# A layer with two token mixers on eight cores: first unit rearranged with filler matmuls, weights of unit 2 loaded by kind, output weights issued one unit later, one output tile ahead of the last norm sums

## The chip, the cores and the metric

The kernel runs on the 8 cores of one Trainium2 chip. Each core takes one of the 8 batch entries, with no exchange between cores. The metric is the device time of the slowest core in microseconds (us). Before the change it is 966.92 us, the median of 3 runs (966.31 to 967.08).

## The reference

Per batch entry, x is 4096 rows by 1024 columns in float32. One RMS norm feeds one input projection of 1024 by 6144, whose columns fall into six kinds of 1024. Two mixers follow, each with a SiLU gate; one output projection of 2048 by 1024, a residual add and a final RMS norm end it.

```
xn = rms_norm(h, ln_g)
proj = xn @ w_in            # splits: b_gate, c_gate, x_conv, g_conv, x_lru, g_lru
y_conv = b_gate * causal_conv3(c_gate * x_conv)
y_conv = headwise_rms_norm(y_conv, 8, conv_out_g) * silu(g_conv)
u = causal_conv4(x_lru) + conv_b
r, i = sigmoid(blockdiag(w_a) u + b_a), sigmoid(blockdiag(w_i) u + b_i)
a = exp(8 * r * log_sigmoid(lam));  h_t = a_t h_{t-1} + sqrt(1 - a_t^2) (i_t u_t)
y_lru = headwise_rms_norm(h_t, 16, lru_out_g) * silu(g_lru)
h = h + concat(y_conv, y_lru) @ w_out
out = rms_norm(h, final_g)
```

## The kernel before, in words

**Units.** The rows are cut into 4 blocks of 1024 positions, and each block into 8 units of 128 channels: 32 units (`NU`), numbered u. A unit multiplies the normed, transposed rows (`xnT`) with its six kinds of weights: X (recurrent input), XC (conv input), GL and GC (gates), CC and BB (conv gates). Each kind has two halves of 512 positions, and `proj(h, u, q)` makes the q-th of the twelve: 8 matmuls of 128x512 into one of four PSUM banks. The order of the twelve stands in a table, `ORDER0` for unit 0. A bank is taken again four projections later, after its reader is done.

**Row tiles.** The rows are also cut into 32 tiles of 128 rows (g). Tiles 0 to 7, which unit 0 needs at once, go this way: a load into Y (`load_x`), a sum of squares on ScalarE (`square_row`), the reciprocal root there by Ln and Exp (`rstd_in`), the normed tile on VectorE (`mk_xn`), eight 128x128 transposes on TensorE (`transposes`), and a copy to `xnT` by VectorE (`put_xT`) or, for tiles 4 and 5, by ScalarE (`copy_xT`). `proj_first(h, t)` makes the part of kind X that belongs to tile t alone. Later tiles take the root on GpSimd (`stat_in`, `pow_in`) and are transposed by a DMA that SyncE issues (`transpose_x`).

**Output.** Out tile g is made by `out_half(h, g, i)`: 16 matmuls of 128x512 over the 16 chunks of `wout`. It starts in unit 9 with tile 0, after three projections of that unit, one tile for each unit from then on. The first `out_half` waits for all eight pieces of `wout` (`d_wo`). After the last unit (u = 32 = `NU`) only output work is left. `norm_conv` and `norm_lru` make the head sums of squares for the norms of the unit before.

**Queues.** The engines run in program order and meet through semaphores. GpSimd issues the loads that cast float32 to bfloat16: `cast_kind` (one kind, 128x1024), `cast_w(h, u)` (all six kinds of unit u, 128x6144, into `wbuf[u % 2]`, which waits for the last BB of unit u - 2) and `load_wout(h, q)` (one eighth of the output weights). SyncE issues the row loads, the transposes and the stores. The kinds X, XC, GL, GC and CC of unit 0 are loaded in float32 and cast by VectorE (`cast_first`).

The lines to keep in mind, of GpSimd's loop:

```
save_a(h, u)
cast_w(h, u + 2)
if u < 8:
    load_wout(h, u)
save_h(h, u)
```

Of the kernel before, what the change touches and what calls it, by code (L numbers as in the profile page):

```python
# [20 lines left out]
PC = 18  # L21
LN_HALF = math.log(0.5)
# [8 lines left out]
          ("GL", 1), ("GC", 1), ("CC", 0), ("CC", 1), ("BB", 0), ("BB", 1))  # L31
# [4 lines left out]
FIRST = ("X", "XC", "GL", "GC", "CC")  # L36

# [4 lines left out]
def build_program(NM=4):  # L42
# [96 lines left out]
    v_W = sem("v_W")  # L139
    d_wk = [[sem("d_wk%d%s" % (u, k)) for k in KINDS] for u in range(2)]  # L140
    d_wo = [sem("d_wo%d" % i) for i in range(8)]
# [66 lines left out]
    for u in range(NU + 9):  # L208
        if out_of(u) is not None:
            aux.append(("O", 2 * out_of(u)))  # L210
        if 1 <= u <= NU:
# [3 lines left out]
        if out_of(u) is not None:  # L215
# [90 lines left out]
    def sp_program(h):  # L306
        h.dma_start(out=g_row, in_=lng_d).then_inc(d_lng, 16)
        load_x(h, 0)
        load_w(h, "X")
        for g in (1, 2, 3):  # L310
            load_x(h, g)
        load_w(h, "XC")
        for g in (4, 5, 6, 7):
            load_x(h, g)
        for kind in ("GL", "GC", "CC"):
            load_w(h, kind)
        h.dma_start(out=ones[:], in_=ones_d).then_inc(d_nrm, 16)
# [18 lines left out]
        h.dma_start(out=out_d[LAST * 128:, H:], in_=last_p[:, H:]).then_inc(d_end, 16)  # L336
# [65 lines left out]
    def pool_program(h):  # L402
        h.memset(one_row, 1.0).then_inc(p_one, 1)
        h.memset(mhalf[:], -0.5).then_inc(p_ini, 1)
        h.memset(epsb[:], EPS).then_inc(p_ini, 1)
        h.memset(oneb[:], 1.0).then_inc(p_ini, 1)
        h.memset(lnhb[:], LN_HALF).then_inc(p_ini, 1)
        h.memset(HC[:], 0.0).then_inc(p_ini, 1)
        h.memset(HL[:], 0.0).then_inc(p_ini, 1)
        h.memset(HS[:], 0.0).then_inc(p_ini, 1)  # L410
        h.memset(gw[:], 0.0).then_inc(p_gw, 1)
        h.wait_ge(p_ini, NINI)
        halo_x(h, 0)
        halo_a(h, 0)
        h.wait_ge(d_ws[FIRST.index("GL")], 16)
        h.dma_start(out=gw_in, in_=gw_d.rearrange("p (g e) -> p g e", e=64)).then_inc(d_gw, 16)
        cast_kind(h, 0, 5)
        for k in (0, 1, 4, 2, 3, 5):
            cast_kind(h, 1, k)
        for u in range(NU + 9):  # L420
            if 1 <= u < NU:
                halo_x(h, u)
            if u < NU:
                save_x(h, u)
            if u == 0:
                pow_in(h, 8)
# [12 lines left out]


    def proj(h, u, q):
# [4 lines left out]
        if kind == "X" and m == 0:  # L446
            h.wait_ge(*xt_done(5))
# [21 lines left out]
    def proj_first(h, t):  # L469
# [108 lines left out]

    def pe_program(h):
# [10 lines left out]
        for u in range(NU + 9):  # L590
# [47 lines left out]
            if u == NU:  # L638
                out_half(h, NG - 8, 0, "early")
# [53 lines left out]
    def rstd_in(h, g):  # L693
# [5 lines left out]
        h.wait_ge(a_LI, g + 1)  # L699
# [130 lines left out]
    def end_act(h):  # L830
# [9 lines left out]
        h.activation(out=junk[:, half(1)], in_=last_x[:, half(1)], func=AF.Square, accum_out=st[:, 1:2]).then_inc(a_last, 1)  # L840
        h.wait_ge(a_last, 3)
        h.activation(out=st[:, 0:1], in_=st[:, 1:2], func=AF.Ln, scale=1.0 / D, bias=st[:, 3:4]).then_inc(a_last, 1)
        h.wait_ge(a_last, 4)
        h.activation(out=st[:, 2:3], in_=st[:, 0:1], func=AF.Exp, scale=-0.5).then_inc(a_last, 1)
        h.wait_ge(a_last, 5)
        h.wait_ge(v_last, 1)
        h.activation(out=last_p[:, half(0)], in_=last_p[:, half(0)], func=AF.Copy, scale=st[:, 2:3]).then_inc(a_end, 1)
        h.wait_ge(a_end, 1)
        h.dma_start(out=out_d[LAST * 128:, 0:H], in_=last_p[:, half(0)]).then_inc(d_end, 16)

    def act_program(h):
# [14 lines left out]
        copy_xT(h, 4)  # L866
        copy_xT(h, 5)
        h.wait_ge(v_par, 3)
        for u in range(NU + 9):
# [27 lines left out]
            if u == 0:  # L897
# [15 lines left out]
                square_row(h, "in", 9)
                mult(h, u)
# [201 lines left out]
    def end_product(h, i):  # L1116

        buf, sr, so, n = xr_of(LAST - 3)
        h.wait_ge(so, 16 * n)
        h.wait_ge(v_O, 2 * LAST + i + 1)  # L1120
        h.tensor_tensor(out=last_p[:, half(i)], in0=last_x[:, half(i)], in1=fgb[:, half(i)], op=ALU.mult).then_inc(v_last, 1)

    def end_dve(h):
        end_product(h, 1)
        h.wait_ge(v_last, 2)
        h.wait_ge(a_last, 5)
        h.tensor_scalar(out=last_p[:, half(1)], in0=last_p[:, half(1)], scalar1=st_o[LAST % 2][:, 2:3], scalar2=None,
# [22 lines left out]
    def dve_program(h):  # L1150
# [26 lines left out]
        for u in range(NU + 9):  # L1177
# [22 lines left out]
            if u == 0:  # L1200
# [5 lines left out]
                spread_exchanged(h)  # L1206
# [114 lines left out]
```

## Time and profile before

| | |
|---|---|
| median of 3 runs | 966.92 us |
| profiled execution, its own time | 966.73 us |
| its span on the slowest core (core 5) | 965.6 us |
| spans of the 8 cores | 963.1 to 965.6 us |
| TensorE busy | 945.4 us, 98% |
| VectorE, ScalarE, GpSimd busy | 790.8, 821.2, 151.9 us |
| granted TensorE clock, mean of core 5 | 0.996 |

Busy times say which engine is full; the idle stretches of that engine, and the stretches in which its granted clock is below 1, say where time is lost. Times in the rows count from the start of the span of core 5.

### The profile page before, as it was taken

To read this page: it belongs to the slowest core of one execution; us is meant where nothing else is said; L and a number is where in the kernel's file an instruction comes from. 1 tells how busy PE (TensorE), PEld (TensorE's weight loads), DVE (VectorE), ACT (ScalarE), POOL (GpSimd) and SP (SyncE) were. 2 spreads that over 40 slices of the span, in tenths; PEclk is the share of its full clock that TensorE was granted. 3 is DMA by queue.
4 is the path that set the end of the run, shared out by engine and by line. 5 is a ranking of instruction groups with operands and counts; after the bars stand their busy time and mean duration, and the time that the engine had idled before them with its cause. 6 is when DMAs were issued, how large, how long until landed. Compare 5 with 4: busy or idle time off the path is not lost.

```text
span 965.6 us, 16923 instructions; the slowest of 8 cores (963.1 to 965.6 us)
## 1 busy us (share of the span) xinstructions
PE 945.4 (98%) x4656; PEld 420.3 (44%) x4656; DVE 790.8 (82%) x849; ACT 821.2 (85%) x1173; POOL 151.9 (16%) x274
## 2 busy tenths in 40 slices
PE   5999999999999999999999999999999999999997
PEld 3544444444444444444444444444444444444443
DVE  4799999998888888888888898888787787788544
ACT  5799999999988988988988988988888988888522
POOL 1222222221111112221112211111000001100000
PEclk9999999999999999999999999999999999999999
DMA  8888877787545566455566555655334555330342
GB/s 256 166 153 151 135 131 134 132 150 143 100 111 118 106 135 138 106 110 119 105 134 140 107 109 119 104 113 120 71 79 81 99 110 109 76 79 18 96 171 109
DMA packets 47467, 114.51 MB, mean 119 GB/s; under 512 B 28177, under 2 KB 28305, under 8 KB 43538
## 3 DMA queue, kind: packets, MB, share of 16 engines
q0 software_dynamic: 6624, 53.48, 34.8%
q1 hardware_dynamic: 40322, 59.59, 22.0%
q8 instruction: 42, 0.69, 0.3%
q14 instruction: 47, 0.39, 0.1%
q10 hardware_dynamic: 432, 0.37, 0.1%
HBM read 143.83 MB, written 16.78 MB: 166 GB/s over the span
## 4 chain that ended last, share of the span: by engine, by line
PE 94%; ACT 2%; DMA 1%; DVE 1%; issue 1%; SPq 0%; POOL 0%; ACTq 0%; DVEq 0%; POOLq 0%
PE ps L465 67%; PE ps L575 22%; PE ps L512 1%; DMA Y<-x 1%; PE ps L524 1%; PE ps L515 1%; PE ps L540 1%; ACT cS L691 0%; PE ps L544 0%; SPq L267 0%; PE ps L529 0%; DVE l L1059 0%; POOL sti L362 0%; ACT xnT L704 0%; PE ps L478 0%
## 5 line engine op out<-in xcount | busy, mean ns | idle before, releaser
L465 PE MATMUL ps<-xnT,wbuf 128*128 128x512 bf16 x3056 | 682.6, 380 | 0.8 <-ACT l L724 0.5
L465 PEld LDWEIGHTS ps<-xnT,wbuf 128*128 128x128 bf16 x3056 | 295.3, 98 | 370.0 <-issue 22.6
L575 PE MATMUL ps<-wout,Y 128*128 128x512 bf16 x1024 | 230.5, 381 | 0.3 <-ACT cA L813 0.3
L575 PEld LDWEIGHTS ps<-wout,Y 128*128 128x128 bf16 x1024 | 100.5, 98 | 122.4 <-issue 2.9
L967 DVE SCALAR_TENSOR_TENSOR l<-l,PAR,l 128x1024 f32<-128x1024 f32 x96 | 123.2, 1283 | 11.9 <-ACT l L724 3.0
L1002 DVE SCALAR_TENSOR_TENSOR cB<-cA,PAR,cB 128x1024 f32<-128x1024 f32 x64 | 82.1, 1283 | 6.6 <-POOL cA L389 3.4
L367 POOL TENSOR_TENSOR sto<-sto,mhalf 128x1 f32<-128x1 f32 x31 | 30.5, 984 | 356.1 <-DVE sto L1077 356.1
L1105 DVE TENSOR_TENSOR xr<-ps,xr 128x512 f32<-128x512 f32 x56 | 38.3, 687 | 52.7 <-PE ps L575 52.7
L1059 DVE TENSOR_TENSOR_SCAN l<-l,HS 128x1024 f32<-128x1024 f32 x32 | 75.2, 2351 | 7.5 <-DVE l L1051 7.5
L746 ACT ACTIVATE cSG<-ps 128x512 f32<-128x512 f32 x64 | 37.8, 591 | 34.1 <-PE ps L465 33.8
L1045 DVE SCALAR_TENSOR_TENSOR l<-l,l 128x1024 f32<-128x1024 f32 x32 | 39.2, 1224 | 31.1 <-ACT l L761 31.1
L813 ACT ACTIVATE cA<-ps,epsb 128x512 f32<-128x512 f32 x64 | 40.5, 687 | 16.3 <-PE ps L524 16.3
L753 ACT ACTIVATE l<-ps,PAR 128x512 f32<-128x512 f32 x64 | 44.6, 698 | 8.9 <-PE ps L512 6.9
L691 ACT ACTIVATE cS<-xin 128x1024 bf16<-128x1024 f32 x28 | 30.4, 1084 | 24.0 <-DVE xin L1105 24.0
L691 ACT ACTIVATE cS<-xr 128x1024 bf16<-128x1024 f32 x27 | 28.5, 1057 | 25.9 <-DVE xr L1105 25.9
L362 POOL TENSOR_TENSOR sti<-sti,mhalf 128x1 f32<-128x1 f32 x24 | 28.7, 1198 | 118.9 <-DVE sti L1071 118.9
L400 POOL COPY HS<-l 128x1 f32<-128x1 f32 x32 | 19.7, 615 | 174.1 <-DVE l L1059 174.1
L724 ACT ACTIVATE l<-ps,PAR 128x512 f32<-128x512 f32 x64 | 46.5, 783 | 0.0
L1051 DVE TENSOR_TENSOR l<-l 128x1024 f32<-128x1024 f32 x32 | 39.2, 1226 | 8.2 <-ACT l L773 7.5
L1008 DVE TENSOR_TENSOR cB<-ps,cB 128x512 f32<-128x512 f32 x64 | 41.2, 686 | 3.2
L740 ACT ACT_TABLE_LOAD x32 | 41.1, 1283 | 1.9 <-PE ps L465 1.4
L988 DVE TENSOR_TENSOR cA<-ps,cB 128x512 f32<-128x512 f32 x64 | 41.8, 684 | 1.0 <-PE ps L465 0.9
(104 smaller groups left out, 1143.0 us busy)
## 6 DMA issues: line engine op xcount, KB each, us to landing
wbuf<-w_in_r POOLq DMA_DIRECT2D x30, 1536.0 KB, 14.6
xin<-x SPq DMA_DIRECT2D x28, 512.0 KB, 5.3
xr<-x SPq DMA_DIRECT2D x28, 512.0 KB, 14.1
out<-xr SPq DMA_DIRECT2D x27, 512.0 KB, 2.7
Y<-x SPq DMA_DIRECT2D x8, 512.0 KB, 11.4
wout<-w_out_r POOLq DMA_DIRECT2D x8, 512.0 KB, 15.7
l<-w_in_r SPq DMA_DIRECT2D x4, 512.0 KB, 13.8
out<-xin SPq DMA_DIRECT2D x4, 512.0 KB, 2.7
```

Source lines behind the costliest of these rows:

```text
L465: last = h.matmul(b, lhsT=wbuf[s][:, kk, k, :], rhs=xnT[m % 2][:, k, half(i)], start=(k == 0), stop=(k == NK - 1))
L575: last = h.matmul(bank[b], lhsT=y_block(m, t, c), rhs=wout[:, c, half(i)], start=(c == 0), stop=(c == 15))
L691: h.activation(out=junk, in_=buf, func=AF.Square, accum_out=acc[:, 0:1]).then_inc(a_SQ, 1)
L724: h.activation(out=l2[u % 2][:, half(i)], in_=pbank(u, "X", i), func=AF.Identity, scale=PW(j, P_LW + 3), bias=PW(j, P_LB)).then_inc(a_U, 1)
L740: h.activation(out=l5[u % 2][:, half(i)], in_=pbank(u, "GL", i), func=AF.Silu).then_inc(a_SL, 1)
L753: h.activation(out=l3[:, half(i)], in_=bank[abank("R", n)], func=AF.Tanh, scale=0.5, bias=PW(u % 8, P_BAH)).then_inc(a_TR, 1)
L813: h.activation(out=cA[:, half(i)], in_=bank[abank("NC", n)], func=AF.Ln, scale=1.0 / 128, bias=epsb[:]).then_inc(a_LC, 1)
L967: h.scalar_tensor_tensor(out=b[:], in0=l1[:, 3 - k:TS + 3 - k], scalar=PW(j, P_LW + 3 - k), in1=b[:], op0=ALU.mult, op1=ALU.add).then_inc( ...
L988: h.tensor_tensor(out=cA[:, 2 + i * H:2 + (i + 1) * H], in0=pbank(u, "CC", i), in1=cB[:, half(i)], op=ALU.mult).then_inc(v_CX, 1)
L1002: h.scalar_tensor_tensor(out=cB[:], in0=cA[:, 2 - k:TS + 2 - k], scalar=PW(j, P_CW + 2 - k), in1=cB[:], op0=ALU.mult, op1=ALU.add).then_in ...
L1008: h.tensor_tensor(out=cB[:, half(i)], in0=pbank(u, "BB", i), in1=cB[:, half(i)], op=ALU.mult).then_inc(v_Y, 1)
L1059: h.tensor_tensor_scan(out=l2[u % 2][:], data0=l3[:], data1=l4[:], initial=HS[:, j:j + 1], op0=ALU.mult, op1=ALU.add).then_inc(v_H, 1)
```

## The change

Eight edits, on all five engines:

1. GpSimd: `load_wout` runs in units 1 to 8 with piece u - 1, where it ran in units 0 to 7 with piece u.
2. GpSimd: the weights of unit 2 are loaded by kind, each after the second projection of that kind of unit 0 (`cast_second`), where one load came after all twelve.
3. SyncE: in each unit the row load for tile u + 10 is issued ahead of the transpose of tile u + 8.
4. TensorE, unit 0: projection 1 (XC, first half) goes ahead of the transposes of tile 4, the order of tiles 5 to 7 changes, and 26 filler matmuls of 128x128 (`keep_warm`) are put between. `ORDER0` has both halves of CC ahead of the second GL and GC, and the gate matmuls come after projection 7 where they came after 9.
5. Unit 0, other engines: the roots of tiles 5 and 6 move from ScalarE to GpSimd, the cast of GL from VectorE to ScalarE, the xnT copies of tiles 4 and 6 swap engines, and VectorE and ScalarE follow the new order.
6. u = 32: both halves of out tile 23 go ahead of the first part of tile 24 and the norm sums of unit 31; the second half stood behind them. The PSUM banks are dealt out in the new order, and VectorE adds both halves first.
7. Last tile: its second half is made as two quarters of 256 columns, each added and squared by itself.
8. Last tile: ScalarE scales 384 columns and VectorE 640 (`CUT`), where each scaled 512.

```
-          ("GL", 1), ("GC", 1), ("CC", 0), ("CC", 1), ("BB", 0), ("BB", 1))
+          ("CC", 0), ("CC", 1), ("GL", 1), ("GC", 1), ("BB", 0), ("BB", 1))
...
         for u in range(NU + 9):
+            load_x(h, u + 10)
             transpose_x(h, u + 8)
-            load_x(h, u + 10)
...
+    def cast_second(h, kind):
+
+        k = KINDS.index(kind)
+        h.wait_ge(e_proj[kind], 2)
+        h.dma_start(out=wbuf[0][:, k, :, :].rearrange("p k e -> p (k e)"),
+                    in_=win_d[2, :, k * 1024:(k + 1) * 1024]).then_inc(d_w2[k], 16)
...
         halo_a(h, 0)
+        pow_in(h, 5)
+        pow_in(h, 6)
         h.wait_ge(d_ws[FIRST.index("GL")], 16)
...
+            if u == 0:
+                cast_second(h, "X")
+                save_x(h, u)
+                cast_second(h, "XC")
+                cast_second(h, "CC")
+                pow_in(h, 8)
+                save_a(h, u)
+                cast_second(h, "GL")
+                cast_second(h, "GC")
+                cast_second(h, "BB")
+                pow_in(h, 9)
+                save_h(h, u)
+                continue
...
                 cast_w(h, u + 2)
-                if u < 8:
-                    load_wout(h, u)
+                if 1 <= u <= 8:
+                    load_wout(h, u - 1)
                 save_h(h, u)
...
+    def keep_warm(h, n):
+
+        for _ in range(n):
+            h.matmul(bank[2][:, 0:128], lhsT=idb[:], rhs=idb[:], start=True, stop=True)
...
+    def out_quarter(h, q):
+
+        m, t = divmod(LAST, 8)
+        if q == 2:
+            b = aux_free(h, "O", 2 * LAST + 1)
+        else:
+            b = abank("O", 2 * LAST - 2)
+            h.wait_ge(v_O, 2 * LAST - 1)
+        for c in range(16):
+            last = h.matmul(bank[b][:, 0:256], lhsT=y_block(m, t, c), rhs=wout[:, c, q * 256:(q + 1) * 256],
+                            start=(c == 0), stop=(c == 15))
+        last.then_inc(e_O, 1)
...
             if u == 0:
+                proj(h, u, 1)
                 transposes(h, 4)
-                proj(h, u, 1)
+                keep_warm(h, 8)
                 transposes(h, 5)
+                proj_first(h, 4)
+                keep_warm(h, 12)
+                proj_first(h, 5)
                 transposes(h, 6)
-                proj_first(h, 4)
-                proj_first(h, 5)
+                keep_warm(h, 6)
                 transposes(h, 7)
...
             if u == NU:
+                out_half(h, out_of(u), 1)
                 out_half(h, NG - 8, 0, "early")
...
-        for g in (4, 5, 6):
-            mk_xn(h, g)
-        cast_first(h, "GL")
+        mk_xn(h, 4)
+        stat_in(h, 5)
+        mk_xn(h, 5)
+        stat_in(h, 6)
+        put_xT(h, 4)
+        mk_xn(h, 6)
         mk_xn(h, 7)
-        put_xT(h, 6)
         put_xT(h, 7)
...
             if out_of(u) is not None:
                 add_out(h, out_of(u), 0)
+            if u == NU:
+                add_out(h, out_of(u), 1)
```

What follows shows the order of instructions at three places. L numbers are lines of the respective kernel.

GpSimd's queue before, from the end of unit 7 to the end of unit 8: wbuf1 receives the weights of unit 9 and wbuf0 those of unit 10; HS takes the last state of a unit's scan and so marks the unit's end.

```order
L352 DMA wbuf1<-w_in_r 128x6144
L357 DMA wout<-w_out_r 128x2048
L400 COPY HS<-l2_1 128x1
L375 COPY l1<-HL 128x3
L381 COPY HL<-l1 128x3
L362 TENSOR_TENSOR sti1<-sti1,mhalf 128x1
L389 COPY cA<-HC 128x2
L395 COPY HC<-cA 128x2
L352 DMA wbuf0<-w_in_r 128x6144
L400 COPY HS<-l2_0 128x1
```

The same stretch of GpSimd's queue in the changed kernel.

```order
L375 DMA wbuf1<-w_in_r 128x6144
L380 DMA wout<-w_out_r 128x2048
L423 COPY HS<-l2_1 128x1
L398 COPY l1<-HL 128x3
L404 COPY HL<-l1 128x3
L385 TENSOR_TENSOR sti1<-sti1,mhalf 128x1
L412 COPY cA<-HC 128x2
L418 COPY HC<-cA 128x2
L375 DMA wbuf0<-w_in_r 128x6144
L380 DMA wout<-w_out_r 128x2048
L423 COPY HS<-l2_0 128x1
```

The load in unit 7 was the last piece of the output weights and is now the last but one; the last now stands in unit 8, behind the weight load of unit 10.

TensorE's queue before, from the transposes of tile 4 in unit 0 to its gate matmuls: idb and xn are transposes, 128x128 into ps from xnT is `proj_first`, 128x512 a projection, gw a gate.

```order
L551 MATMUL ps<-idb,xn 128x128 x8
L465 MATMUL ps<-xnT,wbuf 128x512 x8
L551 MATMUL ps<-idb,xn 128x128 x16
L478 MATMUL ps<-xnT,wbuf 128x128 x16
L551 MATMUL ps<-idb,xn 128x128 x8
L465 MATMUL ps<-xnT,wbuf 128x512 x8
L478 MATMUL ps<-xnT,wbuf 128x128 x16
L465 MATMUL ps<-xnT,wbuf 128x512 x48
L515 MATMUL ps<-lUH,gw 128x512 x4
```

The same stretch of TensorE's queue in the changed kernel; L522 are the fillers.

```order
L501 MATMUL ps<-xnT,wbuf 128x512 x8
L592 MATMUL ps<-idb,xn 128x128 x8
L522 MATMUL ps<-idb 128x128 x8
L592 MATMUL ps<-idb,xn 128x128 x8
L514 MATMUL ps<-xnT,wbuf 128x128 x8
L522 MATMUL ps<-idb 128x128 x12
L514 MATMUL ps<-xnT,wbuf 128x128 x8
L592 MATMUL ps<-idb,xn 128x128 x8
L522 MATMUL ps<-idb 128x128 x6
L592 MATMUL ps<-idb,xn 128x128 x8
L501 MATMUL ps<-xnT,wbuf 128x512 x8
L514 MATMUL ps<-xnT,wbuf 128x128 x16
```

The wide projection moved ahead of tile 4, tiles 5 and 6 are interleaved with fillers, and behind the last row stand 32 wide matmuls ahead of the gates where 48 stood.

TensorE's queue before, at its end, from the last gate matmuls of unit 31: cFO and lUH with ones are the norm sums of unit 31.

```order
L512 MATMUL ps<-lUH,gwx 64x512 x2
L465 MATMUL ps<-xnT,wbuf 128x512 x40
L575 MATMUL ps<-wout,Y 128x512 x30
L524 MATMUL ps<-cFO,ones 64x512 x4
L540 MATMUL ps<-lUH,ones 64x512 x4
L575 MATMUL ps<-wout,Y 128x512 x258
```

The end of TensorE's queue in the changed kernel.

```order
L553 MATMUL ps<-lUH,gwx 64x512 x2
L501 MATMUL ps<-xnT,wbuf 128x512 x40
L616 MATMUL ps<-wout,Y 128x512 x46
L565 MATMUL ps<-cFO,ones 64x512 x4
L581 MATMUL ps<-lUH,ones 64x512 x4
L616 MATMUL ps<-wout,Y 128x512 x226
L629 MATMUL ps<-wout,Y 128x256 x32
```

Sixteen output matmuls moved from behind the norm sums to ahead of them, and the last sixteen became 32 of half the width.

## Rows read from the trace of the kernel before

**Rows 1.** The page, part 1: busy us, share of the span, instructions.

```profile
PE 945.4 (98%) x4656; PEld 420.3 (44%) x4656; DVE 790.8 (82%) x849; ACT 821.2 (85%) x1173; POOL 151.9 (16%) x274
```

**Rows 2.** Waits of TensorE, whole span: total us, times, longest us.

```profile
PE ps L551 <- DVE xn L1092: 8.5, 3, 5.0
...
PE ps L540 <- ACT lUH L803: 0.6, 1, 0.6
...
PE ps L465 <- ACT l L724: 0.5, 1, 0.5
...
PE ps L465 <- DVE cB L1008: 0.4, 1, 0.4
```

**Rows 3.** Timeline of GpSimd, ends of units 7 and 8: start us, us, instruction.

```profile
205.41 0.57 POOL L352 DMA_DIRECT2D wbuf<-w_in_r  x1 [3.85 <-PE ps L465]
205.97 0.54 POOL L357 DMA_DIRECT2D wout<-w_out_r  x1
...
227.85 0.58 POOL L352 DMA_DIRECT2D wbuf<-w_in_r  x1 [3.85 <-PE ps L465]
```

**Rows 4.** Landings: the eight of wout; issue at 227.85; the row loads.

```profile
DMA to landing us min/median/max: 15.4/15.7/16.0
...
wbuf<-w_in_r POOLq DMA_DIRECT2D x1, 1536.0 KB, 14.4
...
xin<-x SPq DMA_DIRECT2D x28, 512.0 KB, 5.3
```

**Rows 5.** Timeline of TensorE, end of unit 8 and start of unit 9.

```profile
221.97 10.52 PE L465 MATMUL ps<-xnT,wbuf 128*128 128x512 bf16 x48
232.32 3.62 PE L575 MATMUL ps<-wout,Y 128*128 128x512 bf16 x16
```

**Rows 6.** Stretches: busy us of each engine, granted clock, DMA share, GB/s.

```profile
902.00:907.00 5.00, 4.69 (x16) 1.83 (x15) 0.90 (x1) 4.09 (x6) 0.00 (x0) 0.66 0.00 0
22.00:26.00 4.00, 3.94 (x18) 1.89 (x19) 2.80 (x3) 3.54 (x11) 0.84 (x2) 0.57 1.02 307
```

**Rows 7.** Timeline of TensorE after the last unit; brackets: idle time before.

```profile
900.18 0.64 PE L524 MATMUL ps<-cFO,ones 64*64 64x512 bf16 x4 [0.52 <-DVE cFO L1014]
...
902.39 57.53 PE L575 MATMUL ps<-wout,Y 128*128 128x512 bf16 x258 [0.31 <-ACT cA L813]
```

**Rows 8.** Timelines of VectorE and ScalarE, the tail, and one wide add.

```profile
900.55 1.22 DVE L1020 TENSOR_TENSOR cSG<-cB,cSG 128x1024 f32<-128x1024 f32 x1
...
960.03 0.69 DVE L1105 TENSOR_TENSOR xr<-ps,xr 128x512 f32<-128x512 f32 x1 [1.12 <-PE ps L575]
...
960.81 0.63 ACT L840 ACTIVATE cS<-xr 128x512 bf16<-128x512 f32 x1 [1.45 <-DVE xr L1105]
...
962.37 0.72 ACT L847 ACTIVATE xin<-xin,sto 128x512 f32<-128x512 f32 x1
```

**Rows 9.** Timelines of TensorE and GpSimd in unit 0.

```profile
22.07 0.84 PE L551 MATMUL ps<-idb,xn 128*128 128x128 bf16 x8 [1.27 <-DVE xn L1092]
22.70 3.37 PE L465 MATMUL ps<-xnT,wbuf 128*128 128x512 bf16 x8
...
30.67 1.06 PE L478 MATMUL ps<-xnT,wbuf 128*128 128x128 bf16 x16
...
44.03 1.60 POOL L362 TENSOR_TENSOR sti<-sti,mhalf 128x1 f32<-128x1 f32 x1 [10.36 <-DVE sti L1071]
49.62 0.55 POOL L362 TENSOR_TENSOR sti<-sti,mhalf 128x1 f32<-128x1 f32 x1 [4.00 <-DVE sti L1071]
```

**Rows 10.** SyncE's transpose in unit 7, and the landings of all 24.

```profile
198.99 1.22 SPq L279 DMA_TRANSPOSE xnT<-xn  x1
...
DMA to landing us min/median/max: 3.0/3.5/4.1
```

**Rows 11.** Timeline of VectorE, normed tiles 5 and 7.

```profile
22.71 1.28 DVE L1092 SCALAR_TENSOR_TENSOR xn<-Y,sti,lng 128x1024 bf16<-128x1024 f32 x1 [0.80 <-ACT sti L700]
...
26.63 1.29 DVE L1092 SCALAR_TENSOR_TENSOR xn<-Y,sti,lng 128x1024 bf16<-128x1024 f32 x1 [0.25 <-PE ps L551]
```

More of the change, by code:

```diff
@@ L21 @@
 PC = 18
+CUT = 384
 LN_HALF = math.log(0.5)
@@ L36 @@
 FIRST = ("X", "XC", "GL", "GC", "CC")
+CAST_BY_DVE = ("X", "XC", "GC", "CC")
+ROOT_BY_ACT = (0, 1, 2, 3, 4, 7)
 P_CW, P_LW, P_LB, P_BA, P_BI, P_LAM, P_CG, P_LG = 0, 3, 7, 8, 9, 10, 11, 12
@@ L138, in build_program @@
     d_ws = [sem("d_ws" + k) for k in FIRST]
-    v_W = sem("v_W")
+    v_W, a_W = sem("v_W"), sem("a_W")
     d_wk = [[sem("d_wk%d%s" % (u, k)) for k in KINDS] for u in range(2)]
+    d_w2 = [sem("d_w2" + k) for k in KINDS]
     d_wo = [sem("d_wo%d" % i) for i in range(8)]
@@ L167, in xt_done, with pow_at @@
     def xt_done(g):
-        if g in (4, 5):
-            return a_XT, g - 3
-        return v_XT, g + 1 if g < 4 else g - 1
+        if g in (5, 6):
+            return a_XT, g - 4
+        return v_XT, g + 1 if g < 5 else g - 1
+    def pow_at(g):
+        return g - 4 if g < 8 else g - 5
     LAST = NG - 1
@@ L176, in w_ready @@
     def w_ready(u, kind):
-        if u == 0 and kind in FIRST:
-            return v_W, FIRST.index(kind) + 1
+        if u == 0 and kind == "GL":
+            return a_W, 1
+        if u == 0 and kind in CAST_BY_DVE:
+            return v_W, CAST_BY_DVE.index(kind) + 1
         if u < 2:
             return d_wk[u][KINDS.index(kind)], 16
-        return d_w[u % 2], 16 * (u // 2)
+        if u == 2:
+            return d_w2[KINDS.index(kind)], 16
+        return d_w[u % 2], 16 * (u // 2 - (u % 2 == 0))
     def in_of(u):
@@ L214, in build_program @@
             aux += [("NL", 2 * u - 2), ("NL", 2 * u - 1)]
-        if out_of(u) is not None:
+        if out_of(u) is not None and u != NU:
             aux.append(("O", 2 * out_of(u) + 1))
@@ L335, in sp_program @@
         h.wait_ge(v_end, 1)
-        h.dma_start(out=out_d[LAST * 128:, H:], in_=last_p[:, H:]).then_inc(d_end, 16)
+        h.dma_start(out=out_d[LAST * 128:, CUT:], in_=last_p[:, CUT:]).then_inc(d_end, 16)
         for g in range(NG - 4, LAST):
@@ L345, in cast_kind @@
                     in_=win_d[u, :, k * 1024:(k + 1) * 1024]).then_inc(d_wk[u][k], 16)
+    def cast_second(h, kind):
[3 more added lines that the diff above has]
+                    in_=win_d[2, :, k * 1024:(k + 1) * 1024]).then_inc(d_w2[k], 16)
     def cast_w(h, u):
-        if not 2 <= u < NU:
+        if not 2 < u < NU:
             return
@@ L446, in proj @@
         if kind == "X" and m == 0:
-            h.wait_ge(*xt_done(5))
+            h.wait_ge(*xt_done(6))
             h.wait_ge(*xt_done(7))
@@ L648, in pe_program @@
                 proj(h, u, 4)
-            if out_of(u) is not None and out_of(u) not in (NG - 8, NG - 7):
+            if out_of(u) == LAST:
+                out_quarter(h, 2)
+                out_quarter(h, 3)
+            elif out_of(u) is not None and u != NU and out_of(u) not in (NG - 8, NG - 7):
                 out_half(h, out_of(u), 1)
@@ L665, in pe_program @@
                     proj(h, u, 7)
-                    proj(h, u, 8)
-                    proj(h, u, 9)
+                proj(h, u, 8)
+                proj(h, u, 9)
                 proj(h, u, 10)
@@ L839, in end_act @@
         h.wait_ge(v_O, 2 * LAST + 2)
-        h.activation(out=junk[:, half(1)], in_=last_x[:, half(1)], func=AF.Square, accum_out=st[:, 1:2]).then_inc(a_last, 1)
+        h.activation(out=junk[:, 512:768], in_=last_x[:, 512:768], func=AF.Square, accum_out=st[:, 1:2]).then_inc(a_last, 1)
         h.wait_ge(a_last, 3)
-        h.activation(out=st[:, 0:1], in_=st[:, 1:2], func=AF.Ln, scale=1.0 / D, bias=st[:, 3:4]).then_inc(a_last, 1)
+        h.activation(out=st[:, 0:1], in_=st[:, 1:2], func=AF.Identity, scale=1.0 / D, bias=st[:, 3:4]).then_inc(a_last, 1)
+        h.wait_ge(v_O, 2 * LAST + 3)
         h.wait_ge(a_last, 4)
-        h.activation(out=st[:, 2:3], in_=st[:, 0:1], func=AF.Exp, scale=-0.5).then_inc(a_last, 1)
+        h.activation(out=junk[:, 768:], in_=last_x[:, 768:], func=AF.Square, accum_out=st[:, 1:2]).then_inc(a_last, 1)
         h.wait_ge(a_last, 5)
+        h.activation(out=st[:, 3:4], in_=st[:, 1:2], func=AF.Ln, scale=1.0 / D, bias=st[:, 0:1]).then_inc(a_last, 1)
+        h.wait_ge(a_last, 6)
+        h.activation(out=st[:, 2:3], in_=st[:, 3:4], func=AF.Exp, scale=-0.5).then_inc(a_last, 1)
+        h.wait_ge(a_last, 7)
         h.wait_ge(v_last, 1)
-        h.activation(out=last_p[:, half(0)], in_=last_p[:, half(0)], func=AF.Copy, scale=st[:, 2:3]).then_inc(a_end, 1)
+        h.activation(out=last_p[:, 0:CUT], in_=last_p[:, 0:CUT], func=AF.Copy, scale=st[:, 2:3]).then_inc(a_end, 1)
         h.wait_ge(a_end, 1)
-        h.dma_start(out=out_d[LAST * 128:, 0:H], in_=last_p[:, half(0)]).then_inc(d_end, 16)
+        h.dma_start(out=out_d[LAST * 128:, 0:CUT], in_=last_p[:, 0:CUT]).then_inc(d_end, 16)
     def act_program(h):
@@ L859, in act_program @@
             square_row(h, "in", g)
-            rstd_in(h, g)
+            if g in ROOT_BY_ACT:
+                rstd_in(h, g)
             if g == 0:
@@ L865, in act_program @@
                 h.activation(out=PAR[:, :, P_C], in_=PAR[:, :, P_C], func=AF.Ln, bias=oneb[:]).then_inc(a_par, 1)
-        copy_xT(h, 4)
         copy_xT(h, 5)
+        h.wait_ge(d_ws[FIRST.index("GL")], 16)
+        h.activation(out=wbuf[0][:, KINDS.index("GL"), :, :].rearrange("p k e -> p (k e)"), in_=w_stage["GL"][:],
+                     func=AF.Copy).then_inc(a_W, 1)
+        copy_xT(h, 6)
         h.wait_ge(v_par, 3)
@@ L910, in act_program @@
                 tanh_r(h, u, 1)
+                silu_l(h, u, 1)
                 tanh_i(h, u, 0)
@@ L913, in act_program @@
                 square_row(h, "in", 9)
+                silu_c(h, u, 1)
                 mult(h, u)
@@ L1082, in mk_xn @@
         s = g % 8
-        if g < 8:
-            h.wait_ge(a_RI, g + 1)
+        if g in ROOT_BY_ACT:
+            h.wait_ge(a_RI, ROOT_BY_ACT.index(g) + 1)
         else:
-            h.wait_ge(p_PI, g - 7)
+            h.wait_ge(p_PI, pow_at(g))
         if g >= 2:
@@ L1114, in final_out, with add_quarter, end_product @@
                                op0=ALU.mult, op1=ALU.mult).then_inc(v_F, 1)
[L1116 to L1121, printed above, removed]
+    def add_quarter(h, q):
+        b = abank("O", 2 * LAST + 1 if q == 2 else 2 * LAST - 2)
+        cols = slice(q * 256, (q + 1) * 256)
+        h.wait_ge(e_O, 2 * LAST + q)
+        h.tensor_tensor(out=last_x[:, cols], in0=bank[b][:, 0:256], in1=last_x[:, cols], op=ALU.add).then_inc(v_O, 1)
+    def end_product(h, cols, n):
+        buf, sr, so, k = xr_of(LAST - 3)
+        h.wait_ge(so, 16 * k)
+        h.wait_ge(v_O, 2 * LAST + n)
+        h.tensor_tensor(out=last_p[:, cols], in0=last_x[:, cols], in1=fgb[:, cols], op=ALU.mult).then_inc(v_last, 1)
     def end_dve(h):
[L1124 to L1127, printed above, removed]
+        end_product(h, slice(768, 1024), 3)
+        h.wait_ge(v_last, 3)
+        h.wait_ge(a_last, 7)
+        h.tensor_scalar(out=last_p[:, CUT:], in0=last_p[:, CUT:], scalar1=st_o[LAST % 2][:, 2:3], scalar2=None,
                         op0=ALU.mult).then_inc(v_end, 1)
@@ L1211, in dve_program @@
                 tap_c(h, u, 1)
-                mk_xn(h, 8)
                 tap_c(h, u, 2)
-                iu(h, u)
-                stat_in(h, 9)
+                spread_exchanged(h)
                 mul_b(h, u, 0)
                 mul_b(h, u, 1)
+                iu(h, u)
+                mk_xn(h, 8)
+                stat_in(h, 9)
                 drive(h, u)
@@ L1234, in dve_program @@
             if out_of(u) == LAST:
-                end_product(h, 0)
-            if out_of(u) is not None:
+                end_product(h, half(0), 1)
+                add_quarter(h, 2)
+                end_product(h, slice(512, 768), 2)
+                add_quarter(h, 3)
+            elif out_of(u) is not None and u != NU:
                 add_out(h, out_of(u), 1)
```

15 lines of the change are left out of this document (5 added, 10 removed).

## The prediction

> **What bounds the kernel now.** I read the page first: TensorE is busy for 945.4 of 965.6 us [rows 1]. Then its waits over the whole span [rows 2]: the list has nine lines, the longest total is 8.5 us for normed row tiles at the start, and no line names a load of weights, of output weights or a transposed tile. So between about 55 us and 899 us TensorE takes one matmul after the other, and every microsecond by which one of them is held up there is added to the time in full, while time saved on another engine there is worth nothing. What is left to gain lies at the two ends. Third, the stretches with a granted clock below 1 [rows 6]: 0.57 over 22 to 26 us, behind an idle of 1.27 us in the first unit [rows 9], and 0.66 over 902 to 907 us, behind the waits after the last unit [rows 7]. Each costs stretch times (1 - clock): 4 x 0.43 = 1.7 us and 5 x 0.34 = 1.7 us. The lower level is half of the full clock, 1.2 of 2.4 GHz: 8 wide matmuls in 3.37 us [rows 9] against 48 in 10.52 us, about 0.42 against 0.22 us each [rows 5, 9].
>
> **The output weights a unit later.** This is the edit that decides. The first output matmul, in unit 9, waits for all eight pieces of `wout`. Before, the last piece is issued at 205.97 us, at the end of unit 7 [rows 3], and landed after at most 16.0 us [rows 4], at 222, ten microseconds ahead of that matmul at 232.32 [rows 5]. Now it stands in unit 8, behind the weight load of unit 10, which can't be issued before the last projection of unit 8 is done, since it overwrites that unit's weights. That load was issued at 227.85 [rows 3]; the `wout` piece follows it by 0.56 us, as in unit 7, at 228.4. All eight `wout` loads went behind such a load, and all took 15.4 to 16.0 us, median 15.7 [rows 4]. So it lands at 228.4 + 15.7 = 244.1, and TensorE stands from 232.3 to 244.1: **11.8 us**. Lower bound with 15.4: 11.5. Upper bound: 12.1 with 16.0, and 12.7 with 0.6 more, since the weight load ahead of it took 14.4 us in this unit [rows 4] and other loads may share the way. Behind that matmul the rest of unit 9 queues on TensorE; ScalarE and VectorE wait for its projections, the next weight load for its last one, so all of the schedule moves and nothing is caught up. The start of the wait and the landing both hang on the end of unit 8, so gains in earlier units don't shorten it.
>
> **The clock behind that wait.** Both falls in rows 6 came after far shorter idles (1.27 us, and some 1.4 us in three pieces). I expect the same half clock once more, at the same price, **1.7 us**; nothing at the least, 2.2 if TensorE stays down a little longer.
>
> **u = 32.** Now TensorE idles three times: 0.52 and 0.31 us at the matmuls of [rows 7] and 0.6 for lUH [rows 2], 1.4 us. Sixteen matmuls (3.45 us, from 3.62 in [rows 5] with the last one's drain) now stand ahead of them, so they are reached at 899.7 + 3.45 = 903.1, when cFO (900.2) and lUH (901.7) are long there. What is late next is the bank of the second early part, which waits for ScalarE to read the first norm sum: that can begin only when the sum exists, and takes 0.69 us against some 0.6 us of other norm sums, so about 0.2 us stays. With the gap the clock fall goes as well: 1.2 + 1.7 = **2.9 us** gained. Lower bound 1.2, if the clock falls anyway. VectorE adds one more half (0.69 us as in [rows 8]) before the gates of unit 31; it sat idle behind them, so that is free.
>
> **The tail.** The last chain is add, square, Ln, Exp, scale, store. The add goes from 512 to 256 columns: 0.69 us for 512 and 1.22 for 1024 [rows 8] give about 0.53 us for 512 columns, so 0.27 less. The square (0.63) by the same share loses about 0.23, and ScalarE's scaling of 384 instead of 512 columns about 0.1 of its 0.72 [rows 8]. The other quarter's work lies under the 1.7 us of the last 16 narrow matmuls. Sum about 0.6, less a little for the extra semaphore steps: **0.5 us** gained, 0.3 to 0.7.
>
> **Unit 0.** The end of kind X (31.7 us now: 30.67 + 1.06 in [rows 9]) releases the rest. It hangs on normed tile 7, made at 26.63 + 1.29 = 27.9 [rows 11]. For tiles 5 and 6 the root now takes the way VectorE, GpSimd, VectorE. The nearest rows are two of GpSimd's roots in this unit, 1.60 and 0.55 us [rows 9]; with the first, tile 5 starts at 23.9 instead of 22.71 [rows 11], and as VectorE runs in order, tile 7 ends 1.8 us later; with the second 0.2 earlier, as ScalarE saves four small operations. The wide projection runs at full clock ahead of the gap, but while TensorE waits for tile 5 it idles about as long as before (the 8 fillers last only some 0.5 us), and at half clock fillers cost 0.11 us each. X ends 0.5 earlier to 1.5 later. After that, the two waits of 0.5 and 0.4 us [rows 2], when unit 1 wants banks and norm inputs, should go, since gates and CC come two projections earlier: 0.9 gained. Net from 1.4 gained to 0.6 lost; I take **0.5 gained**.
>
> **At nothing:** the loads of unit 2 by kind (unit 1 lies between, 22 us of TensorE; if they were late it would show as a weight wait, of which there is none today), and the row load ahead of the transpose, 0.5 us later in SyncE's queue. What that costs without cover is the second rival.
>
> **Sum.** 11.8 + 1.7 - 2.9 - 0.5 - 0.5 = +9.6 us. The profiled execution took 966.73 us, 0.2 below the median of the runs; the sum goes on the median: 966.9 + 9.6 = **976.5 us**. Its own range, from the bounds: 974 to 979.
>
> **Rivals.** *The piece lands on its own time* (faster). If the `wout` piece is not held behind the weight load, it lands like a row load of the same size, 5.3 us after issue [rows 4]: 233.7, a wait of 1.4 us. The time is then 966.9 + 1.4 - 3.9 = 964.4, or 966.1 with a clock fall. The change is even when the landing takes 3.9 us longer than TensorE's arrival allows, at 236.2, or 7.8 us after issue. Against it: eight pieces of eight landed at 15.4 or later. The Trainium skill, "DMA: Bandwidth & Descriptors", section "Queues, rings and completion order", says that descriptors of a ring are consumed in order, but that completion is not first in, first out for one issuing engine, so a small later transfer may be done first; its fit of 2.0 us plus bytes at 436 GB/s would make it an estimated 4.4 us for the 1 MB read. I give 6 in 100.
>
> *The transposes come late* (slower still). In unit 7 the transpose of tile 15 is issued at 198.99 and lands after 3.0 to 4.1 us [rows 10]; unit 8 needs it at its second projection, near 206.4 (unit 8 ends 24 wide matmuls, 5.2 us, ahead of 232.3, at 227.1; less a unit of 22.44, the distance of the weight loads in [rows 3]; plus 8 wide matmuls, 1.73). If it now waits behind the 0.5 us issue and the 5.3 us of a row load, it lands near 208.3: 1.9 us of wait and up to 1.7 of clock, total 980. Units 16 and 24 are longer and have more room. 7 in 100.
>
> *The end doesn't improve*: a new wait takes the place of the old ones after u = 32, and the clock falls there as before: 979.4. 3 in 100.
>
> **Chances and range.** Forecast 84 in 100. Within 0.2% (1.9 us, about what a measurement of this kernel can tell from no change) nearly nothing lies between the cases: faster 0.06, same 0.01, slower 0.93. The range reaches from 974.0 to 979.5.
>
> **What the profile after would show.** A wait of TensorE at the first output matmul on the DMA of `wout`, one time, 11 to 13 us, and the granted clock at half for some 3 to 4 us behind it. No weight wait elsewhere. After the last unit no idle over 0.3 us and a granted clock of 1. The last quarter's add near 0.42 us. X of unit 0 ending between 31 and 33 us. The forecast is wrong if the wait at the first output matmul is under 8 us.

## The result and the profile after

The changed kernel takes 976.89 us (median of 4 runs, 976.41 to 977.0), the one before 966.62 us (median of its 4). The ratio is 1.0105, with a 95% interval of 1.0088 to 1.0123: 10.3 us slower. The profiled execution took 976.82 us; spans by core 972.4 to 975.8 us. In a few of the executions below, the cores of one die ran at a lower granted clock and took longer by 6% or more; the ratios leave these out, and without them no median would be more than about 0.1 us lower.

The waits of TensorE in the changed kernel, to set beside [rows 2]: total us, times, longest us, on the slowest core (core 1).

```profile
PE ps L616 <- DMA wout<-w_out_r: 11.3, 1, 11.3
PE ps L592 <- DVE xn L1160: 8.7, 3, 4.2
PE ps L637 <- DMA fgb<-ln_g: 2.8, 1, 2.8
PE ps L616 <- ACT cA L872: 0.8, 1, 0.8
PE ps L514 <- DVE xnT L1165: 0.5, 1, 0.5
PE ps L556 <- DVE lUH L1043: 0.2, 1, 0.2
```

Two lines are new. One is long: the first output matmul on the DMA of the output weights. The other, 0.2 us at L556, is the gate matmuls of unit 0, which are now reached before their input lUH is cast. The two waits on L465 in [rows 2] are gone, the three after the last unit are one of 0.8 us. The page of the changed kernel says the same in its digits, a hole a quarter of the way along, and the chain that ended last now has a DMA in it:

```profile
PE   5999999995999999999999999999999999999997
...
PEclk9999999998999999999999999999999999999999
...
PE 94%; DMA 3%; DVE 1%; issue 1%; ACT 0%; SPq 0%; POOL 0%; DVEq 0%; ACTq 0%; POOLq 0%
```

The chain that ended last, from the end of unit 8 to the middle of unit 9 (start us, us, what), core 1:

```profile
224.96 2.17 PE ps L501 x10
...
227.66 0.57 POOL wbuf L375
228.23 15.01 DMA wout<-w_out_r
243.24 0.35 issue
243.59 5.91 PE ps L616 x16
249.50 1.73 PE ps L501 x8
```

It reads in one line: the last projection of unit 8 ends, GpSimd issues the weights of unit 10, then the `wout` piece, which lands 15.0 us later, a little under the 15.4 to 16.0 of [rows 4]. The cores differ: the wait is 11.3 to 11.6 us on five of them and 9.7 to 9.9 us on cores 0, 2 and 4, where the piece lands 13.4 to 13.6 us after its issue. Then sixteen matmuls take 5.9 us where they took 3.6 [rows 5]. Three stretches of the same core, columns as in [rows 6], show why:

```profile
236.00:240.00 4.00, 0.00 (x0) 0.00 (x0) 0.00 (x0) 1.26 (x2) 0.00 (x0) 0.50 0.96 152
...
246.00:248.00 2.00, 2.00 (x6) 0.73 (x5) 0.00 (x0) 0.00 (x0) 0.00 (x0) 0.50 0.00 0
248.00:250.00 2.00, 2.00 (x11) 0.82 (x9) 0.33 (x1) 0.00 (x0) 0.00 (x0) 0.93 0.00 0
```

The granted clock is 0.50, the 1.2 GHz level, during most of the wait and for about 5 us of dense matmuls behind it. From the first of the sixteen matmuls to the next projection it took 249.33 - 243.59 = 5.7 us, against 3.5 us before: 2.3 us lost. By core the same step lost 1.5 us (core 3) to 2.9 us (core 6).

TensorE after the last unit, and its last matmuls (timeline, core 1), beside [rows 7]:

```profile
906.58 10.09 PE L616 MATMUL ps<-wout,Y 128*128 128x512 bf16 x46
916.60 0.41 PE L565 MATMUL ps<-cFO,ones 64*64 64x512 bf16 x4
916.84 0.39 PE L581 MATMUL ps<-lUH,ones 64*64 64x512 bf16 x4
917.99 48.94 PE L616 MATMUL ps<-wout,Y 128*128 128x512 bf16 x226 [0.77 <-ACT cA L872]
966.77 3.66 PE L629 MATMUL ps<-wout,Y 128*128 128x256 bf16 x32
```

And the tail on VectorE and ScalarE, beside [rows 8]: the last add is 0.42 us and the store is issued 2.61 us after it starts (973.14 in the trace), where it was issued 3.13 us after (963.16 against 960.03).

```profile
970.53 0.42 DVE L1188 TENSOR_TENSOR xr<-ps,xr 128x256 f32<-128x256 f32 x1 [0.29 <-PE ps L629]
...
972.45 0.62 ACT L911 ACTIVATE xin<-xin,sto 128x384 f32<-128x384 f32 x1
973.14 0.35 ACTq L913 DMA_DIRECT2D out<-xin  x1
```

**The account, on core 5 in both executions** (its spans are 965.6 and 975.7 us). TensorE reaches the first output matmul 0.4 us earlier (231.9 instead of 232.3), the gain of units 0 and 1, and waits 11.5 us, so that matmul starts 11.1 us later (243.44 against 232.32). The half clock adds 2.4 us: the next projection starts 13.5 us later (249.29 against 235.78). That distance stays to the last unit: the first output matmul behind unit 31 is 13.5 us later too (906.53 against 893.02). The last matmul ends only 10.5 us later (970.38 against 959.92), so the new order of u = 32 gains 3.05 us: about 1.4 at the stops and 1.65 by the clock that doesn't fall. From there to the end of the span it is 0.35 us shorter. Sum: 11.1 + 2.4 - 3.05 - 0.35 = +10.1 us, which is the difference of the spans.

### The profile page after: what moved, and what is told of

Its sections match the earlier page's. It is cut to its first block, busy times and chain, and to the rows that moved or that the text cites. A ratio compares the mean times of both kernels' runs of the same rounds, so it can differ in the third digit from the quotient of the medians.

```text
span 975.8 us, 17029 instructions; the slowest of 8 cores (972.4 to 975.8 us)
## 1 busy us (share of the span) xinstructions
PE 945.9 (97%) x4698; PEld 422.7 (43%) x4698; DVE 790.8 (81%) x852; ACT 822.9 (84%) x1173; POOL 156.4 (16%) x281
## 4 chain that ended last, share of the span: by engine, by line
PE 94%; DMA 3%; DVE 1%; issue 1%; ACT 0%; SPq 0%; POOL 0%; DVEq 0%; ACTq 0%; POOLq 0%
PE ps L501 67%; PE ps L616 23%; DMA wout<-w_out_r 2%; DMA Y<-x 1%; PE ps L553 1%; PE ps L556 1%; PE ps L565 1%; PE ps L581 1%; PE ps L629 0%; PE ps L570 0%; PE ps L585 0%; SPq L283 0%; DVE l L1035 0%; DVE xn L1160 0%; PE ps L514 0%
## 5 line engine op out<-in xcount | busy, mean ns | idle before, releaser
L616 PE MATMUL ps<-wout,Y 128*128 128x512 bf16 x1008 | 227.7, 382 | 12.1 <-DMA wout<-w_out_r 11.3
L390 POOL TENSOR_TENSOR sto<-sto,mhalf 128x1 f32<-128x1 f32 x31 | 30.8, 993 | 366.4 <-DVE sto L1145 366.4
L1100 DVE SCALAR_TENSOR_TENSOR Y<-cSG,PAR,cA 128x1024 bf16<-128x1024 f32 x32 | 40.9, 1277 | 2.8 <-ACT cA L877 2.8
L1108 DVE SCALAR_TENSOR_TENSOR Y<-l,PAR,l 128x1024 bf16<-128x1024 f32 x32 | 40.9, 1279 | 1.0 <-ACT l L887 1.0
## 6 DMA issues: line engine op xcount, KB each, us to landing
Y<-x SPq DMA_DIRECT2D x8, 512.0 KB, 11.8
```

The source lines that it names most:

```text
L616: last = h.matmul(bank[b], lhsT=y_block(m, t, c), rhs=wout[:, c, half(i)], start=(c == 0), stop=(c == 15))
L1100: h.scalar_tensor_tensor(out=y_of(m, 0, j), in0=tiles8(cSG[u % 2][:]), scalar=PW(j, P_CG), in1=tiles8(cA[:, 0:TS]), op0=ALU.mult, op1=ALU. ...
L1108: h.scalar_tensor_tensor(out=y_of(m, 1, j), in0=tiles8(l5[u % 2][:]), scalar=PW(j, P_LG), in1=tiles8(l4[:]), op0=ALU.mult, op1=ALU.mult).t ...
```

## The experiments

Two sets of four ran, each set on one chip with its own runs of the kernel before (966.57 and 966.69 us). Ratios are to these.

**e1, edit 1 undone.** GpSimd's loop loads `wout` in units 0 to 7 again, piece 0 in the branch of unit 0:

```
+                load_wout(h, 0)
                 save_h(h, u)
...
-                if 1 <= u <= 8:
-                    load_wout(h, u - 1)
+                if u < 8:
+                    load_wout(h, u)
```

> The changed kernel with edit 1 undone: the output weights are issued in units 0 to 7 again, all else as changed. Theory: the wait of 11.5 us at the first output matmul and the half clock behind it (about 2.3 us) are all that the change lost, so this runs in 976.9 - 13.8 = 963 us, no wait of TensorE on a DMA after the start, and about 3.5 us under the kernel before. Rival (the other edits cost something that the wait hides, for instance the transposes behind the row loads): 966 us or more, with a new wait in the list. Rival (the gains at the end are smaller than summed, since the clock fell after unit 31 on one core alone before): 964.5 to 965.5.

Measured 963.22 us, ratio 0.9966 (0.9954 to 0.9978). The theory's number is 963. The wait for `wout` is gone, and no core's clock falls in unit 9. So edit 1 alone cost 13.7 us, and the other seven gained 3.4. One thing was new: on two cores TensorE waits for ScalarE in unit 1. Waits of TensorE, core 6, and ScalarE's timeline there:

```profile
PE ps L502 <- ACT l L800: 1.3, 1, 1.3
```

```profile
61.22 1.06 ACT L751 ACTIVATE cS<-xin 128x1024 bf16<-128x1024 f32 x1 [1.67 <-DMA xin<-x]
62.18 0.19 ACT L751 ACTIVATION_READ_ACCUMULATOR cS<-xin 128x1 f32 x1
62.27 1.04 ACT L888 ACTIVATE l<-l 128x1024 f32<-128x1024 f32 x1
63.33 1.28 ACT L800 ACT_TABLE_LOAD   x1
64.62 0.60 ACT L800 ACTIVATE l<-ps 128x512 f32<-128x512 f32 x1
```

ScalarE stands 1.67 us for the load of row tile 10 before its square, and everything behind the square in its queue is late, the first SiLU of unit 1 among them, on whose bank TensorE then waits. The load is issued once tile 8 is normed, which starts at 48.7 us here where it started at 45.8 before; the load itself is issued at 50.0 us instead of 48.6, and the kinds of unit 2 and the first piece of `wout` are now under way near it. This trace alone doesn't show that they make it late; e5, with no piece in unit 0, bears on it.

**e2, edit 1 alone on the kernel before.**

```
-                if u < 8:
-                    load_wout(h, u)
+                if 1 <= u <= 8:
+                    load_wout(h, u - 1)
```

> The kernel before with edit 1 alone. Theory: one wait of 11 to 12 us on the DMA of wout at the first output matmul and 2.3 us of half clock, 966.7 + 13.8 = 980.5 us. Rival (the wait exists only together with the kinds of unit 2 loaded by themselves or the new order of SyncE, which crowd the DMA engines): under 970 us.

Measured 980.42 us, ratio 1.0144 (1.0125 to 1.0162); expected 980.5. The wait is there without any other edit, 9.9 to 12.1 us by core; slowest core, core 2:

```profile
PE ps L575 <- DMA wout<-w_out_r: 12.1, 1, 12.1
```

**e3, the piece ahead of the weight load.**

```
+                if u == 8:
+                    h.wait_ge(e_proj["BB"], 2 * u + 2)
+                    load_wout(h, u - 1)
                 cast_w(h, u + 2)
-                if 1 <= u <= 8:
+                if 1 <= u <= 7:
```

> The changed kernel, but in unit 8 the last piece of the output weights is issued ahead of the weight load of unit 10, after the same wait for the last projection of unit 8, so at 227.7 us as the first of the two. Theory (the piece is late because it is queued behind 1536 KB): it lands 4 to 6 us after its issue, TensorE waits 0 to 2 us for it, and the time is 963 to 966 us. Rival (any load issued there takes 15 us, since the DMA engines are busy or the path by GpSimd is slow): the wait stays at 10 us or more and the time at 975 or more.

Measured 967.18 us, ratio 1.0008 (0.9999 to 1.0018), 1.2 us above the theory's range. Landings of the eight pieces on the slowest core (core 6), of which the shortest is the last piece's, and the waits on core 6 and on core 0:

```profile
DMA to landing us min/median/max: 7.5/15.3/16.6
```

```profile
PE ps L619 <- DMA wout<-w_out_r: 3.2, 1, 3.2
```

```profile
PE ps L619 <- DMA wout<-w_out_r: 0.8, 1, 0.8
```

Swapping two issues 0.56 us apart takes the last piece's landing from 13.4 to 15.3 us, by core, to 5.0 to 7.7 us, and takes 9.7 us off the median. So the place in the queue decides, not the size of the piece. The eight cores fall into two groups. On cores 0, 2 and 7 the piece lands in 5.0 to 5.1 us, as the theory had it, and TensorE waits 0.7 to 0.8 us and keeps its clock. On the other five it lands in 6.4 to 7.7 us and TensorE waits 2.1 to 3.4 us. The clock stays up behind the waits of 2.1 and 2.5 us and falls behind those of 3.0, 3.2 and 3.4 us (cores 3, 6 and 5), where the sixteen matmuls and the step behind them lose 1.7, 2.9 and 1.6 us. The slowest core sets the time. Why five cores land later is open.

**e4, the norm sums split,** on e1: after the last unit the conv sums go ahead of the first part of tile 24.

```
             if u == NU:
                 out_half(h, out_of(u), 1)
+                norm_conv(h, u - 1, 0)
+                norm_conv(h, u - 1, 1)
                 out_half(h, NG - 8, 0, "early")
...
             if 1 <= u <= NU:
-                norm_conv(h, u - 1, 0)
-                norm_conv(h, u - 1, 1)
+                if u < NU:
+                    norm_conv(h, u - 1, 0)
+                    norm_conv(h, u - 1, 1)
```

> As the first run of this set, and after the last unit the two norm sums of the conv branch go ahead of the first part of tile 24, the two of the recurrent branch stay behind it. Theory (the 0.8 us wait there is ScalarE's read of the first norm sum, which can't begin before the sum): the wait goes, 0.8 us less than the first run, near 962.3 us. Rival (the wait moves to the norm sums, as their input is not ready 3 us earlier, or another bank is late): no difference.

Measured 962.79 us, ratio 0.9961 (0.9947 to 0.9974), 0.4 us under e1, which the spread of the runs doesn't tell apart. The trace does: TensorE is busy for all of 900 to 922 us on core 6, where it was busy for 21.23 of 22 in e1 (stretch, busy us, granted clock, DMA share, GB/s):

```profile
900.00:922.00 22.00, 22.00 (x106) 1.00 0.20 73
```

Two cores wait 0.6 us in unit 1, as in e1.

**e5, the version that beats both:** e4 with the output weights in units 1 to 7 (the lines against the changed kernel).

```
-                if 1 <= u <= 8:
+                if 1 <= u <= 7:
                     load_wout(h, u - 1)
+                if u == 7:
+                    load_wout(h, 7)
```

> The changed kernel with the norm sums split as in e4_sums_split and the output weights loaded in units 1 to 7, two pieces in unit 7. Theory (in e4_sums_split a core or two waited 0.6 us in unit 1 for a square of row tile 10, whose load shares the DMA engines with the first piece of the output weights and the kinds of unit 2; with no piece in unit 0 it lands in time, and eight pieces issued by 206 us are there by 225): no wait of TensorE on ScalarE in unit 1, none on the output weights, 962.2 to 962.8 us, 0 to 0.6 under e4_sums_split. Rival (the second piece in unit 7 lands after 232 us, behind a piece and a weight load): a wait on the DMA of wout and 964 us or more.

Measured 962.48 us (961.92 to 963.1), ratio 0.9956 (0.9944 to 0.9969): 4.2 us under the kernel before. Its waits on the slowest core, core 3, are all of unit 0:

```profile
PE ps L594 <- DVE xn L1165: 8.4, 3, 4.4
PE ps L639 <- DMA fgb<-ln_g: 2.6, 1, 2.6
PE ps L516 <- DVE xnT L1170: 0.6, 1, 0.6
PE ps L558 <- DVE lUH L1048: 0.2, 1, 0.2
```

No core waits on ScalarE in unit 1. That wait came on 4 of 16 cores with a piece in unit 0 (e1, e4) and on none of 40 without one (changed kernel, e3, e5, e6, e8). Against e4 the median moved by 0.3 us, less than the spread.

**e6, e5 without the fillers.**

```
-                keep_warm(h, 8)
...
-                keep_warm(h, 12)
...
-                keep_warm(h, 6)
```

> The kernel of e5_two_in_seven without the 26 filler matmuls in unit 0. Theory (the fillers keep the clock up while TensorE waits for row tiles 5 to 7): the granted clock falls in 18 to 34 us on about half of the cores, as it did on 5 of 8 before the change, and where it falls the end of kind X comes 0.5 to 1.5 us later; the slowest core decides, so 0.3 to 1.5 us slower. Rival (TensorE waits there for row loads and normed tiles whatever its clock is): within 0.2 us of e5_two_in_seven.

Measured 962.75 us, ratio 0.9960 (0.9947 to 0.9972), 0.3 us above e5: not told apart, and between the two expectations. With fillers the granted clock over 18 to 34 us stayed at 1.00 on all eight cores of the changed kernel, e1, e3, e4, e5 and e8; without them it fell on one core of e6, on 5 of 8 before, on 4 in e2 and 3 in e7. The one core of e6, core 5, was that execution's slowest (961.5 us):

```profile
18.00:34.00 16.00, 12.74 (x108) 0.89 1.02 272
```

The theory expected a fall on about half of the cores. Most of the falls seem to have gone with the new order of the work (1 core of 8 in e6 against 12 of 24 in the old order), and one core is little evidence that the fillers prevent the rest. Averaged over the eight cores kind X ends at 30.4 us in both e5 and e6, so no gain by the fillers shows; what they save on a slowest core stays open.

**e7, edits 6 to 8 alone on the kernel before.** Its lines are those of edits 6 to 8; the change shows a part of them (the out tile ahead of the norm sums and `out_quarter`).

> The kernel before with edits 6, 7 and 8 alone: the out tile ahead of the norm sums, the quarters and the cut at 384 columns. Theory: the three waits of 1.4 us become one of 0.8, the clock falls on no core after unit 31, and the tail is 0.5 us shorter: 1.1 us on a core whose clock did not fall, up to 2.8 on one where it did, so 964.0 to 965.5 us against 966.6 before. Rival (the gain of 3.4 us in e1_wout_back comes from unit 0): 966.2 us or more.

Measured 964.64 us, ratio 0.9977 (0.9968 to 0.9986): 2.05 us gained. TensorE keeps the wait of 0.8 us, and no clock falls over 900 to 922 us. With e1 at 3.35 us this leaves 1.3 us for edits 2 to 5. They are differences of medians on two chips, good to some 0.3 us. The traces agree: averaged over eight cores, the conv norm sums in unit 8 start at 210.5 us in e1 and at 211.4 us in e7.

**e8, e5 with edit 3 undone.**

```
-            load_x(h, u + 10)
             transpose_x(h, u + 8)
+            load_x(h, u + 10)
```

> The kernel of e5_two_in_seven with edit 3 undone: in each unit SyncE issues the transpose ahead of the row load again. Theory (transposed tiles and row loads both have a unit of room, so their order changes nothing that TensorE waits for): within 0.3 us of e5_two_in_seven. Rival (in unit 0 the load of row tile 10 stands behind the transpose of tile 8, 1.3 us later, and the square of unit 1 waits for it): 0.5 to 1.5 us slower, with a wait of TensorE on ScalarE near 65 us.

Measured 962.85 us, ratio 0.9960 (0.9946 to 0.9973): no difference from e5 that these runs can tell, and no new wait. So no cost and no gain of edit 3 shows here.

## Why the prediction was right

**The cause.** Forecast 976.5, measured 976.9; as a difference, +9.6 forecast and +10.3 measured, on a kernel before that came out 0.3 us lower. The last piece behind the weight load of unit 10 was the whole loss: e2 shows it alone, e1 shows it away, e3 shows that the place in the queue makes it. The wait was put at 11.8 us and is 11.5 on core 5, 11.3 on core 1. The rival in which the piece lands on its own is out: 15.0 us in the chain. Its price, 5.3 us "like a row load of the same size", was low for most cores: the piece writes as much as a row load but reads 1 MB of float32, and issued first it took 5.0 to 5.1 us on three cores and 6.4 to 7.7 on five (e3). The Trainium skill ("DMA: Bandwidth & Descriptors", "Queues, rings and completion order") says, in its paragraph on the queues of SyncE and ScalarE, that completion is not first in, first out for one issuing engine. On GpSimd's queue no small later transfer came first here: the sixteen pieces issued behind a weight load on core 5 before and core 1 after took 14.5 to 16.0 us, and on all cores none took under 13.2.

**The clock behind the wait** was undersized: 1.7 us forecast, 2.2 as the bound, 2.3 measured on core 1 and 2.4 on core 5. I took the price of the falls in [rows 6], which came after 1.3 to 1.4 us of idle and lasted some 3.4 us; here the half clock held for about 5 us of matmuls instead of the 3 to 4 expected. The length of the idle alone does not set this: behind 11.5 us core 3 lost 1.5 us, and in e3 core 6 lost 2.9 behind 3.2 us. What sets it stays open.

**u = 32** was the step that was partly wrong. Forecast 2.9 us, with 0.2 us of wait left and "no idle over 0.3 us". The wait that stays is 0.77 us: TensorE reaches the sums with all inputs ready, but ScalarE's read of the first sum (0.69 us) starts at 917.16 us, when the last of the other sums is nearly done (917.2); I had counted 0.6 us of sums beside it. Core 5 gained 3.05 us all the same. The norm sums with their stops took 2.7 us before (899.66 to 902.39) and take 1.4 now (916.55 to 917.94), as the sums that stood apart now run one behind the other, which I had not counted. That makes up for the wait, and it is luck. And the clock fall of 1.7 us that I counted as gained was on core 5 alone: over 900 to 922 us the other seven cores of that execution kept 1.00. As core 5 was the slowest core of that execution, the gain was real for it; for the medians e7 gives 2.05 us with the tail, where 3.4 was forecast, so some 1.5 us for this edit.

**The tail,** 0.5 us, holds to the store's issue: 3.13 to 2.61 us. The store itself took 0.2 us longer, so to the end of the span 0.35 us is left.

**Unit 0,** 0.5 gained, with bounds from 1.4 gained to 0.6 lost: 0.4 on core 5 in the trace, 1.3 by the medians of e1 and e7. GpSimd's two new roots took 0.55 us each, the lower of the two rows that I had (core 1; the same on core 5):

```profile
22.96 0.55 POOL L385 TENSOR_TENSOR sti<-sti,mhalf 128x1 f32<-128x1 f32 x1 [19.45 <-DVE sti L1139]
25.18 0.55 POOL L385 TENSOR_TENSOR sti<-sti,mhalf 128x1 f32<-128x1 f32 x1 [1.67 <-DVE sti L1139]
```

The parts came out otherwise than forecast. With that root normed tile 5 was to start 0.2 us earlier than 22.71 and starts at 23.36 on core 5. The two waits of 0.9 us went, but the gate matmuls are now reached before lUH is ready and cost about 0.9 us more with their stop (1.6 us from the end of the projections ahead of them to the next projection, where it was 0.7). The gain is that kind X ends earlier: 31.4 us instead of 31.7 on core 5, and on average of the eight cores 30.8 instead of 31.7, beyond the 0.5 us that I had as a bound.

**The sum.** By the medians, wait and clock cost 13.7 us (13.5 forecast), the end gained 2.05 (3.4) and units 0 and 1 gained 1.3 (0.5). The last two errors partly cancel, so that the total lies within 0.7 us is in part luck; that the loss is this one wait is not. The stated range was also narrower than its own terms: all bounds at once give 973.4 to 980.9 us.

**What I had costed at nothing** was nothing in the changed kernel: the transposes didn't come late (the second rival; e8), and no wait list names a load of unit 2, though no run undoes that edit alone. But I had not seen that the edits in unit 0 and the move of `wout` are tied. With `wout` back in unit 0, e1 and e4 show a wait in unit 1 of 0.6 to 1.3 us on two cores each. That speaks for moving the first piece and leaves no reason to move the last.

## What to carry to other kernels

A load that is shifted by one step in a loop has to be followed to its last instance: here seven of eight pieces had room, and the eighth went behind a transfer three times its size that could not start before the consumer was 5 us away. When a series must start later, its end need not move with it; two pieces in one unit cost nothing that shows here. And a clock fall read from one core's trace is an event of that execution, so look at all cores before counting it as a term.

## What the runs showed of the hardware

- Behind idles of 9.7 to 11.6 us (changed kernel, all cores) the granted clock stood at half when the matmuls began, and the fall cost 1.5 to 2.9 us. The longest idles had both ends of that range: 1.5 us behind 11.5 (core 3), 2.9 behind 11.6 (core 6).
- In e3 the clock fell behind idles of 3.0, 3.2 and 3.4 us, at a cost of 1.7, 2.9 and 1.6 us, and did not fall behind idles of 0.7, 0.8, 2.1 and 2.5 us.
- After three waits of 1.4 us in all the clock fell on one core of eight (core 5 before, core 0 in e2), and on none of eight after one of 0.8 us (changed kernel, e1, e3, e7).
- Two loads issued 0.56 us apart by GpSimd: 512 KB behind 1536 KB landed 13.4 to 15.3 us after its issue, by core (changed kernel), and ahead of it 5.0 to 7.7 us (e3).
